# One decoder step on one core: block 4's threshold search moves to the second search, two PE steps among the Q chunks, masks 6 and 7 among the attention pairs

## The chip, the cores and the metric

The kernel runs on one core of a Trainium2 chip, as one program. The metric is the device time of one execution in microseconds (us), the median of the runs made. PE is the matrix engine (TensorE), DVE the vector engine, ACT the scalar engine, POOL GpSimd, SP the engine that only issues transfers.

## What is computed

One layer of a hybrid decoder over a prompt of 1024 tokens and 8 sample rows: one input projection, a causal pooling mixer, an attention in which each query sees only the 256 keys that an indexer scores highest, gates, an output projection and a feed-forward part. The part that the change concerns is the choice of the keys:

```python
def indexer_select(qi, wi, ki, q_pos, k_pos, n_top):
    s = jnp.einsum('bqhd,bld->bqhl', qi, ki) * IDX_DIM ** -0.5
    w = wi * IDX_HEADS ** -0.5
    score = jnp.einsum('bqh,bqhl->bql', w, jax.nn.relu(s))
    score = jnp.where((k_pos[None, :] <= q_pos[:, None])[None], score, -jnp.inf)
    return lax.top_k(score, n_top)[1]
...
idx = indexer_select(qb, qib, wib, ki, q_pos, k_pos, n_top)   # prompt: 8 blocks of 128 queries
idx = indexer_select(qi, wi, ki_all, q_pos, k_pos, n_top)     # sample: 8 rows, 2049 keys each
k_sel, v_sel = k[idx], v[idx]                                  # sample: from a paged cache
probs = softmax(where(valid, logits + bias, -inf))
```

## The kernel before

**How the top 256 are found.** Prompt block i (128 queries, one a partition) has 128(i+1) keys, so blocks 2 to 7 need a choice. Their scores lie in `SC`, as `scs[i]`. No list is made for them: a search of 32 rounds, one for each bit, finds the score of rank 256 of every query (`thr`). A round counts the scores at or above the trial value (`count`, L1391, one DVE instruction for each block) and corrects the bit in two small instructions (`update`, L1363 and L1365). `to_mask` (L1376) then turns the scores of a block into a mask that is added to its logits. For blocks 6 and 7 `late_mask` does the same in five steps.

**The sample rows** have 2049 keys each, spread over 16 lanes. A round of their search is a count (L1432), a transpose (L1436), a sum (L1438), a copy (L1440) and a transpose back (L1443). They need true lists, since their keys are fetched from the cache: after the search, ties are summed on PE (`sum_sample_ties`), then lanes (`sum_lanes`), ranks are turned (`turn_ranks`), three large one-hot tables are made on DVE (L1502 to L1504) and PE makes the list out of them (`list_keys`). DVE writes `list_i` (L1510), on which POOL issues 16 indirect transfers for the keys (L936) and 16 for the values (L946).

**Who searches what, and when.** Three searches run on DVE's one queue. The *early* one holds blocks 2 and 3: two rounds at a time are put wherever DVE would wait, 23 before the first search. The *first search* (loop at L1431) holds the sample rows and block 4 on DVE, and block 5 on ACT: `sign_round` (L1105) is a Sign with a sum of its output (L1107) and a rescaling (L1109), one round of it for each round of DVE. DVE's update waits for both. ACT issues its rounds between evacuations of the U and Q projection: `rounds_before(x)` of them ahead of chunk x. Then comes the *last search*, blocks 6 and 7, 32 rounds, five of them ahead of the sample softmax.

**PE's order** meanwhile: 24 chunks of the U and Q projection (`slab_chunk`, L574; chunk x is 8 matmuls of 128x344, two passes each), of which 12 to 23 are Q; the pooling matmuls (L633, 12); the projection of the pooling branch (L727, 24 chunks x of 4 matmuls), with the sample steps put ahead of certain chunks by the table `before` (L713); the sample values (L710); the gate projection (L748, 24 chunks in split precision); then the attention. POOL does the window sums of the mixer (L917 to L932) as soon as U is there, the split of x (L941), and the merges (L967).

**The attention** runs over 32 pairs n (block i = n // 4, two heads each). PE: logits of n+1, values of n-1, transposes of the probabilities of n. DVE: `row_min` of n+1 (logits plus mask, with the row's extreme), then half of the copies of the transposes; ACT the exponentials and the other copies; POOL adds mask and bias of the last 256 keys (`near_add`, L982). DVE's first `row_min` waits for the masks and for POOL's last merge.

Of the kernel before, what the change touches and what calls it, by code (L numbers as in the profile page):

```python
# [79 lines left out]
def decoder_layer(nc, x_prompt, x_sample, cache_k, cache_v, cache_idx_k, state_pool, page_table, ln1, w_in,  # L80
# [30 lines left out]
    with ExitStack() as outer:  # L111
# [49 lines left out]
        with ExitStack() as ctx:  # L161
# [222 lines left out]
            ROUNDS_AHEAD = 5  # L384
# [76 lines left out]
            def _(pe):  # L461
# [127 lines left out]
                def sum_sample_ties():  # L589
                    pe.wait_ge(sm_step, STEP["ties"])  # L590
                    pe.wait_ge(lanes_made, 1)
                    mm(ps[:, 6, 0:P + 2], same16[:, :, :].rearrange("p b r -> p (b r)"), seq[:, :], start=True, stop=True)
                    mm(ps[:, 6, 256:256 + P + 1], before16[:, :], seq[:, 0:P + 1], start=True, stop=True).then_inc(sm_made, 1)

# [27 lines left out]

                pe.wait_ge(poolw_in, 16)
# [4 lines left out]
                for g in range(NG):  # L628
# [10 lines left out]
                def sum_lanes():  # L639
                    pe.wait_ge(sm_step, STEP["gone"])  # L640
                    mm(ps[:, 6, 400:401], before16[:, :], gone[:, P - 1:P], start=True, stop=True).then_inc(sm_made, 1)

                def turn_ranks():
                    pe.wait_ge(sm_step, STEP["ranked"])
                    tr(ps[:, 6, 0:P], rank, ident[:, :])
                    mm(ps[:, 6, P:P + NB], near_rank.rearrange("p x r -> p (x r)"), fold16[:, :], start=True, stop=True).then_inc(sm_made, 1)
# [67 lines left out]
                before = {0: [sum_lanes], 1: [turn_ranks], 5: [list_keys], 8: [begin_sample_logits],  # L714
# [101 lines left out]
            def _(pool):  # L816
# [154 lines left out]
                for n in range(PAIRS):  # L971
# [8 lines left out]
                    if n % 4 == 0 and i >= FIRST_TOPK:  # L980
                        pool.wait_ge(mask_ready, i - FIRST_TOPK + 1)
# [5 lines left out]
            def _(act):  # L987
# [117 lines left out]
                def sign_round(r):  # L1105
                    act.wait_ge(thr_step, 2 * EARLY_ROUNDS + 2 * r)
                    A(at_least[:, 2, 0:lens[5]], scs[5], ACT.Sign, bias=thr[:, 2:3].bitcast(F32), scale=-1.0, accum_out=sign_sum[:, :]).then_inc(signs_counted, 1)  # L1107
                    act.wait_ge(signs_counted, 2 * r + 1)
                    A(cntB[:, 33:34], sign_sum[:, :], ACT.Identity, bias=half_len[:, :], scale=-0.5).then_inc(signs_counted, 1)  # L1109

                def rounds_before(x):
                    return min(32, max(0, (7 * x) // 4 - 1))
# [166 lines left out]
            def _(dve):  # L1279
# [68 lines left out]
                SAMPLE = 0  # L1348
                col_of = {4: 1, 5: 2, 2: 3, 3: 4, 6: 5, 7: 6}
# [54 lines left out]
                def pair_round(cols, blocks, r):  # L1404
                    for c, i in enumerate(blocks):
                        count(c, i, cntA[:, c:c + 1])
                    counts[0] += 2
                    dve.wait_ge(counted, counts[0])
                    update(cols, cntA[:, 0:2], BITS - 1 - r)
# [3 lines left out]
                def early_rounds(n):  # L1413
                    for r in range(early[0], min(early[0] + n, BITS)):
                        pair_round(slice(3, 5), (2, 3), r)
# [13 lines left out]
                FIRST = slice(SAMPLE, 3)  # L1429
                assert done[0] == 2 * EARLY_ROUNDS  # L1430
                for r, bit in enumerate(range(BITS - 1, -1, -1)):  # L1431
                    V.tensor_scalar(scum[:, 0:P + 1], SS[:, :], thrF[:, SAMPLE:SAMPLE + 1], None, ALU.is_ge, ALU.add,  # L1432
                                    accum_out=lane_cnt[:, 31:32]).then_inc(lane_step, 1)
                    count(0, 4, cntB[:, 32:33])
# [9 lines left out]
                    counts[0] += 2  # L1444
                    dve.wait_ge(counted, counts[0])
                    dve.wait_ge(signs_counted, 2 * r + 2)
                    update(FIRST, cntB[:, 31:34], bit)
# [34 lines left out]
                early_rounds(1)  # L1482
                dve.wait_ge(sm_made, SM["ranks_turned"])
# [31 lines left out]
                settle(slice(3, 5))  # L1515
# [9 lines left out]
                for k, i in enumerate((2, 3, 4, 5)):  # L1525
                    to_mask(k, i)

                dve.wait_ge(mask_ready, 4)
                for r in range(ROUNDS_AHEAD):
                    pair_round(slice(5, 7), (6, 7), r)  # L1530
# [17 lines left out]
                for r in range(ROUNDS_AHEAD, BITS):  # L1548
                    pair_round(slice(5, 7), (6, 7), r)
                settle(slice(5, 7))  # L1550
# [21 lines left out]
                for k, i in ((4, 6), (5, 7)):  # L1572
# [987 lines left out]
```

## Time and profile before

| | |
|---|---|
| median of 3 runs | 1624.27 us (1621.79 to 1626.20) |
| profiled execution | 1626.26 us, its span 1624.6 us |
| PE busy | 1554.4 us, 96% of the span |
| DVE busy | 946.4 us, 58% |
| POOL, ACT busy | 597.1 us, 559.4 us |
| mean granted PE clock | 0.984 |

Times of single instructions are counted from the start of the span. A timeline row gives the start, the time from first start to last end, the engine, the line, the operation, output and inputs with partitions and elements, and the count of merged instructions; in brackets the engine's idle time before it and what ended it. A windows row gives the stretch and its length, then busy time and count for each engine, the granted PE clock (1.00 is 2.4 GHz, 0.50 is 1.2 GHz), the share of time that the DMA engines were busy, and GB/s. The PE count of a matmul row has both passes of a float32 matmul in it.

### The profile page before, as it was taken

To read this page: it belongs to the slowest core of one execution; us is meant where nothing else is said; L and a number is where in the kernel's file an instruction comes from. 1 tells how busy PE (TensorE), PEld (TensorE's weight loads), DVE (VectorE), ACT (ScalarE), POOL (GpSimd) and SP (SyncE) were. 2 spreads that over 40 slices of the span, in tenths; PEclk is the share of its full clock that TensorE was granted. 3 is DMA by queue.
4 is the path that set the end of the run, shared out by engine and by line. 5 is a ranking of instruction groups with operands and counts; after the bars stand their busy time and mean duration, and the time that the engine had idled before them with its cause. 6 is when DMAs were issued, how large, how long until landed. Compare 5 with 4: busy or idle time off the path is not lost.

```text
span 1624.6 us, 25488 instructions
## 1 busy us (share of the span) xinstructions
PE 1554.4 (96%) x9345; PEld 1360.6 (84%) x9345; DVE 946.4 (58%) x2161; ACT 559.4 (34%) x1156; POOL 597.1 (37%) x546
## 2 busy tenths in 40 slices
PE   7998999979999988999999999999999999999997
PEld 4553466647997566999899899999999999999997
DVE  3215898897997665422536855554454555555546
ACT  2113364414423655322334514224223133242233
POOL 2101007365544321211121737336355264373450
PEclk9999999998898999999999999999999999999999
DMA  5531011033110001421011302102011021020103
GB/s 173 99 108 53 7 40 41 20 91 85 40 40 14 2 2 42 120 81 47 27 40 40 104 27 78 44 34 77 26 52 52 26 77 52 26 77 26 52 1 117
DMA packets 91041, 87.56 MB, mean 54 GB/s; under 512 B 17214, under 2 KB 81358, under 8 KB 90957
## 3 DMA queue, kind: packets, MB, share of 16 engines
q1 hardware_dynamic: 79591, 73.74, 14.8%
q0 software_dynamic: 3392, 9.97, 2.7%
q10 hardware_dynamic: 7982, 2.83, 0.7%
q8 instruction: 48, 0.79, 0.2%
q14 instruction: 28, 0.23, 0.0%
HBM read 78.30 MB, written 8.45 MB: 53 GB/s over the span
## 4 chain that ended last, share of the span: by engine, by line
PE 57%; DVE 1%; POOL 1%; issue 1%; ACT 0%; POOLq 0%; DVEq 0%
PE banks L1938 27%; PE banks L2035 15%; PE banks L108 13%; DVE yo L2512 0%; PE banks L1895 0%; PE banks L1876 0%; PE banks L2052 0%; POOL wL L2086 0%; ACT XH L2154 0%; POOL hnL_lo L2099 0%; DVE hnL_hi L2367 0%; POOL dL L2083 0%; POOL T4L L2099 0%; ACT sH L2147 0%; ACT resid L2151 0%
## 5 line engine op out<-in xcount | busy, mean ns | idle before, releaser
L2086 POOL TENSOR_TENSOR wL<-w_raw,wH 128x512 fp32r<-128x512 f32 x176 | 230.8, 1322 | 314.9 <-ACT wH L2197 313.8
L1938 PE MATMUL banks<-hnH,wH 128*128 128x344 f32 x704 | 225.8, 321 | 2.2 <-POOL wL L2086 0.8
L1938 PE MATMUL banks<-hnH,wL 128*128 128x344 f32 x704 | 224.7, 319 | 0.0
L2499 DVE TENSOR_TENSOR resid<-resid,banks 128x344 f32<-128x344 f32 x264 | 132.1, 512 | 96.7 <-PE banks L2035 96.7
L2035 PE MATMUL banks<-aH,dH 128*128 128x344 f32 x528 | 169.3, 321 | 0.0
L2035 PE MATMUL banks<-aH,dL 128*128 128x344 f32 x528 | 169.1, 320 | 0.0
L2035 PE MATMUL banks<-aL,dH 128*128 128x344 f32 x528 | 168.2, 319 | 0.0
L1391 DVE TENSOR_SCALAR_CACHE_REDUCE pta<-SC,thr 128x384 uint8<-128x384 f32 (+4 forms) x160 | 144.0, 930 | 2.2 <-POOL SC L867 0.2
L2197 ACT ACTIVATE wH<-w_raw 128x512 fp32r<-128x512 f32 x176 | 109.7, 627 | 73.1 <-PE banks L1938 40.4
L1938 PEld LDWEIGHTS banks<-hnH,wH 128*128 128x128 f32 x704 | 132.1, 188 | 3.2 <-issue 1.9
L1938 PEld LDWEIGHTS banks<-hnH,wL 128*128 128x128 f32 x704 | 132.3, 188 | 0.0
L108 PE MATMUL banks<-XH,sH 128*128 128x344 f32 x384 | 125.0, 326 | 2.7 <-DVE gated L2323 2.7
L108 PE MATMUL banks<-XH,sL 128*128 128x344 f32 x384 | 123.8, 322 | 0.0
L108 PE MATMUL banks<-XL,sH 128*128 128x344 f32 x384 | 123.8, 322 | 0.0
L2078 POOL TENSOR_TENSOR sL<-slab_raw,sH 128x1024 fp32r<-128x1024 f32 x16 | 38.4, 2404 | 214.0 <-ACT sH L2147 214.0
L1938 PE MATMUL banks<-hnL_lo,wH 128*128 128x344 f32 x352 | 112.5, 320 | 0.0
L1938 PE MATMUL banks<-hnL_hi,wH 128*128 128x344 f32 x352 | 112.3, 319 | 0.0
L574 PE MATMUL banks<-hT,big 128*128 128x344 f32 x384 | 112.1, 453 | 0.0
L2211 ACT ACTIVATE p<-banks 128x344 f32<-128x344 f32 x66 | 30.1, 455 | 237.9 <-PE banks L1938 237.9
L574 PEld LDWEIGHTS banks<-hT,big 128*128 128x128 f32 x384 | 72.6, 190 | 37.3
L2035 PEld LDWEIGHTS banks<-aH,dH 128*128 128x128 f32 x528 | 99.3, 188 | 0.0
L2035 PEld LDWEIGHTS banks<-aL,dH 128*128 128x128 f32 x528 | 99.2, 188 | 0.0
(393 smaller groups left out, 3522.7 us busy)
## 6 DMA issues: line engine op xcount, KB each, us to landing
w_raw<-in_w_gate_up_dram SPq DMA_DIRECT2D x22, 1024.0 KB, 5.0
d_raw<-in_w_down_dram SPq DMA_DIRECT2D x11, 1024.0 KB, 4.9
big<-in_w_in_dram SPq DMA_DIRECT2D x12, 512.0 KB, 3.9
W<-in_x_prompt_dram SPq DMA_DIRECT2D x8, 512.0 KB, 6.9
slab_raw<-in_w_in_dram SPq DMA_DIRECT2D x8, 512.0 KB, 4.1
x_nat<-in_x_prompt_dram SPq DMA_DIRECT2D x8, 512.0 KB, 3.7
slab_raw<-in_w_out_dram SPq DMA_DIRECT2D x8, 512.0 KB, 3.9
out_dram<-yo SPq DMA_DIRECT2D x8, 512.0 KB, 2.6
```

Of the source, the lines that this page charges most:

```text
L108: last = nc.tensor.matmul(out, w_cols(w, k), x_cols(x, k), start=(k == 0 and j == 0), stop=(k == nk - 1 and j == 2))
L574: last = mm(ps[:, x % 6, 0:CH], big[:, n % 2, k, :], hT[:, k, chunk(c)], start=k == 0, stop=k == KD - 1)
L1391: V.tensor_scalar(at_least[:, c, 0:lens[i]], scs[i], thrF[:, col_of[i]:col_of[i] + 1], None, ALU.is_ge, ALU.add, accum_out=into).then_inc( ...
L1938: last = mm(out, W_[w][s][:, i * P:(i + 1) * P], x_of(x)(i), start=start and i == 0 and j == 0, stop=stop and i == HALF - 1 and j == 2)
L2035: last = mm(ps[:, 4 + n % 4, 0:CH], D_[w][:, k, m * P:(m + 1) * P], A_[x][:, k, chunk(c)], start=k == 0 and j == 0, stop=k == 1 and j == 2)
L2078: gp.tensor_tensor(sL[:, i % 2, :], raw[:, i % 2, :], f32(sH[:, i % 2, :]), ALU.subtract).then_inc(slab_lo, 1)
L2086: gp.tensor_tensor(wL[s].rearrange("p (k n) -> p k n", k=HALF), quadrant(x, *HOME[name]), f32(wH[s]).rearrange("p (k n) -> p k n", k=HALF) ...
L2197: A(wH[n % 4].rearrange("p (k n) -> p k n", k=HALF), quadrant(x, *HOME[name]), ACT.Copy).then_inc(w_hi, 1)
L2211: A(to, ps[:, bank, 0:CH], ACT.Copy).then_inc(part_copied, 1)
L2499: V.tensor_tensor(resid[:, m, chunk(DOWN_ORDER[o])], resid[:, m, chunk(DOWN_ORDER[o])], ps[:, 4 + n % 4, 0:CH], ALU.add).then_inc(y_done, 1)
```

## The change

1. Block 4 leaves the first search, whose rounds are then the sample rows on DVE and block 5 on ACT, and joins blocks 6 and 7: `search_round` counts three blocks. Four rounds of that search (`ROUNDS_FIRST`) are put ahead of DVE's wait for the turned ranks, four (`ROUNDS_AHEAD`) ahead of the sample softmax, 24 behind it. The mask of block 4 is made at the end of that search.
2. ACT's `rounds_before(x)` becomes 2x - 2, so its last round is ahead of chunk 17 instead of 19.
3. On PE `sum_sample_ties` moves from the pooling matmuls to a place ahead of Q chunk 20, `sum_lanes` to one ahead of chunk 22, `turn_ranks` to one behind chunk 23; `list_keys` and `begin_sample_logits` move up by one chunk.
4. The five steps of each of the masks 6 and 7 move from ahead of the attention to the ends of pairs 16 to 25, one step a pair.

```diff
-            ROUNDS_AHEAD = 5
+            ROUNDS_FIRST, ROUNDS_AHEAD = 4, 4
+            MASKS_BEFORE = {2: 1, 3: 2, 4: 4, 5: 4, 6: 5, 7: 6}
+            LATE_FROM = 16
...
                 def sum_sample_ties():
                     pe.wait_ge(sm_step, STEP["ties"])
+                    pe.wait_ge(stT_evac, 1)
...
+                    if x == 20:
+                        sum_sample_ties()
+                    if x == 22:
+                        sum_lanes()
                     slab_chunk(x)
...
+                turn_ranks()
                 pe.wait_ge(poolw_in, 16)
...
-                    if g == 0:
-                        sum_sample_ties()
...
-                before = {0: [sum_lanes], 1: [turn_ranks], 5: [list_keys], 8: [begin_sample_logits],
+                before = {4: [list_keys], 7: [begin_sample_logits],
...
-                        pool.wait_ge(mask_ready, i - FIRST_TOPK + 1)
+                        pool.wait_ge(mask_ready, MASKS_BEFORE[i])
...
                 def rounds_before(x):
-                    return min(32, max(0, (7 * x) // 4 - 1))
+                    return min(32, max(0, 2 * x - 2))
...
-                col_of = {4: 1, 5: 2, 2: 3, 3: 4, 6: 5, 7: 6}
+                col_of = {5: 1, 2: 2, 3: 3, 4: 4, 6: 5, 7: 6}
...
-                def pair_round(cols, blocks, r):
+                def search_round(cols, blocks, r):
                     for c, i in enumerate(blocks):
                         count(c, i, cntA[:, c:c + 1])
-                    counts[0] += 2
+                    counts[0] += len(blocks)
...
-                    count(0, 4, cntB[:, 32:33])
...
                 early_rounds(1)
+                for r in range(ROUNDS_FIRST):
+                    search_round(SECOND, (4, 6, 7), r)
                 dve.wait_ge(sm_made, SM["ranks_turned"])
...
-                for r in range(ROUNDS_AHEAD):
-                    pair_round(slice(5, 7), (6, 7), r)
+                for r in range(ROUNDS_FIRST, ROUNDS_FIRST + ROUNDS_AHEAD):
+                    search_round(SECOND, (4, 6, 7), r)
...
-                settle(slice(5, 7))
+                settle(SECOND)
+                to_mask(3, 4)
...
-                for k, i in ((4, 6), (5, 7)):
-                    for step in range(5):
-                        late_mask(k, i, step)
...
+                    if LATE_FROM <= n < LATE_FROM + 10:
+                        late_mask(4 + (n - LATE_FROM) // 5, 6 + (n - LATE_FROM) // 5, (n - LATE_FROM) % 5)
```

How the instructions of an engine stand before and after, as lists in program order. PE from the Q chunks (`hT,big`; 8 to a chunk) over the pooling matmuls (`UD,I`) into the projection of the pooling branch (`UD,small`; 4 to a chunk), before:

```order
L574 MATMUL banks<-hT,big 128x344 x88
L633 MATMUL banks<-UD,I 128x344 x3
L592 MATMUL banks<-I,same 128x130
L593 MATMUL banks<-I 128x129
L633 MATMUL banks<-UD,I 128x344 x9
L641 MATMUL banks<-I 128x1
L727 MATMUL banks<-UD,small 128x344 x4
L645 MATMUL banks<-ident,I 128x128
L646 MATMUL banks<-fold,I 128x8
L727 MATMUL banks<-UD,small 128x344 x16
L651 MATMUL banks<-UD,W 128x128 x16
```

and changed:

```order
L576 MATMUL banks<-hT,big 128x344 x56
L595 MATMUL banks<-I,same 128x130
L596 MATMUL banks<-I 128x129
L576 MATMUL banks<-hT,big 128x344 x16
L600 MATMUL banks<-I 128x1
L576 MATMUL banks<-hT,big 128x344 x16
L604 MATMUL banks<-ident,I 128x128
L605 MATMUL banks<-fold,I 128x8
L650 MATMUL banks<-UD,I 128x344 x12
L733 MATMUL banks<-UD,small 128x344 x16
L657 MATMUL banks<-UD,W 128x128 x16
```

The sums of ties stand ahead of the last four Q chunks instead of behind three pooling matmuls, seven chunks behind the transposes of the state; the list stands four chunks into the projection instead of five.

DVE, one round of the first search, before:

```order
L1432 TENSOR_SCALAR I,lane_cnt<-I,thr 128x129
L1391 TENSOR_SCALAR pta,I<-SC,thr 128x640
L1436 STREAM_TRANSPOSE I<-lane_cnt 128x32
L1438 TENSOR_REDUCE lane_tot<-I 128x2
L1440 COPY I<-lane_tot 128x32
L1443 STREAM_TRANSPOSE I<-I 128x32
L1363 TENSOR_SCALAR rej<-I 128x3
L1365 SCALAR_TENSOR_TENSOR thr<-rej,thr 128x3
```

and changed:

```order
L1438 TENSOR_SCALAR I,lane_cnt<-I,thr 128x129
L1441 STREAM_TRANSPOSE I<-lane_cnt 128x32
L1443 TENSOR_REDUCE lane_tot<-I 128x2
L1445 COPY I<-lane_tot 128x32
L1448 STREAM_TRANSPOSE I<-I 128x32
L1369 TENSOR_SCALAR rej<-I 128x2
L1371 SCALAR_TENSOR_TENSOR thr<-rej,thr 128x2
```

The count of 640 scores is gone; the copy and the two updates stay.

DVE in the attention, changed, from the copies of pair 16 to those of pair 17 (an ISA row is the minimum over logits and mask):

```order
L1647 COPY pta<-banks 128x128 x2
L1628 TENSOR_TENSOR qT<-banks,ZR 128x4x128
L1565 TENSOR_SCALAR late,below<-SC,thr 128x896
L1601 ISA W,mn<-banks,SC 128x128
...
L1647 COPY I<-banks 128x128 x2
L1567 TENSOR_SCALAR late<-SC,thr 128x896
```

One step of a mask stands between the copies of a pair and the minimum of the pair after the next.

## Rows read from the trace of the kernel before

**Rows 1.** Windows view, every engine: PE, PEld, DVE, ACT, POOL, then clock, DMA.

```profile
250.00:300.00 50.00, 50.00 (x178) 33.02 (x177) 44.19 (x127) 21.65 (x50) 45.03 (x41) 1.00 0.11 23
```

**Rows 2.** Timeline of PE: the Q chunks 13 to 23, and the first pooling matmuls.

```profile
250.47 51.06 PE L574 MATMUL banks<-hT,big 128*128 128x344 f32 x176
302.37 1.97 PE L633 MATMUL banks<-UD,I 128*128 128x344 f32 x6 [0.84 <-issue]
```

**Rows 3.** Timeline of DVE: a round of the first search before POOL starts.

```profile
207.52 0.35 DVE L1432 TENSOR_SCALAR_CACHE_REDUCE I<-I,thr 128x129 f32<-128x129 f32 x1
207.79 0.88 DVE L1391 TENSOR_SCALAR_CACHE_REDUCE pta<-SC,thr 128x640 uint8<-128x640 f32 x1
208.59 0.21 DVE L1436 STREAM_TRANSPOSE I<-lane_cnt 128x32 f32<-128x32 f32 x1
209.52 0.17 DVE L1363 TENSOR_SCALAR rej<-I 128x3 int32<-128x3 f32 x1
209.92 0.35 DVE L1432 TENSOR_SCALAR_CACHE_REDUCE I<-I,thr 128x129 f32<-128x129 f32 x1
```

**Rows 4.** Timeline of ACT: the same round, and the restart of its rounds behind chunk 12.

```profile
207.52 0.94 ACT L1107 ACTIVATE pta<-SC,thr 128x768 uint8<-128x768 f32 x1 [0.98 <-DVE thr L1365]
208.58 0.30 ACT L1109 ACTIVATE I<-sign_sum,half_len 128x1 f32<-128x1 f32 x1
252.04 0.94 ACT L1107 ACTIVATE pta<-SC,thr 128x768 uint8<-128x768 f32 x1 [0.77 <-ACT I L1130]
```

**Rows 5.** Timeline of POOL and DVE: holds of DVE's small steps, and the search's last update.

```profile
253.11 2.82 POOL L921 TENSOR_SCALAR UD<-W 128x1023 f32<-128x1023 f32 x1
253.51 0.68 DVE L1363 TENSOR_SCALAR rej<-I 128x3 int32<-128x3 f32 x1 [3.22 <-ACT I L1109]
259.41 1.92 POOL L917 TENSOR_TENSOR W<-UD 128x1039 f32<-128x1039 f32 x1
259.57 1.78 DVE L1365 SCALAR_TENSOR_TENSOR thr<-rej,thr 128x3 int32<-128x3 int32 x1
301.27 0.16 DVE L1367 TENSOR_TENSOR thr<-rej,thr 128x3 int32<-128x3 int32 x1
```

**Rows 6.** Timeline of DVE and POOL: ranks read, end of the tables, list, first gather.

```profile
313.84 0.29 DVE L1498 CAST I<-banks 128x128 int32<-128x128 f32 x1
327.17 0.29 DVE L1507 TENSOR_TENSOR I<-banks,fold 128x128 f32<-128x128 f32 x1
328.77 2.67 POOL L936 DMA_INDIRECT W<-in_cache_k_dram,W  x1 [30.14 <-DVE W L1511]
```

**Rows 7.** Timeline of ACT and PE: behind the gathers of the keys.

```profile
353.27 1.16 ACT L1213 ACTIVATE Z<-banks 128x344 f32<-128x344 f32 x3 [19.23 <-remote]
354.97 1.11 PE L679 MATMUL banks<-ident,W 128*128 128x128 f32 x4 [3.84 <-ACT UD L1175]
```

**Rows 8.** Timeline of PE: 8 passes of 128x344 just behind the pause, and later.

```profile
356.28 3.55 PE L727 MATMUL banks<-UD,small 128*128 128x344 f32 x8 [0.20 <-DMA small<-in_w_pool_proj_dram]
362.85 2.48 PE L727 MATMUL banks<-UD,small 128*128 128x344 f32 x8
```

**Rows 9.** Timeline of DVE, PE and POOL: last search's end, masks 6 and 7, attention's start.

```profile
391.00 1.15 DVE L1391 TENSOR_SCALAR_CACHE_REDUCE pta<-SC,thr 128x896 uint8<-128x896 f32 x1
489.57 1.15 DVE L1557 TENSOR_SCALAR_CACHE_REDUCE late<-SC,thr 128x896 uint8<-128x896 f32 x1
504.35 1.22 DVE L1570 SCALAR_TENSOR_TENSOR SC<-late 128x1024 f32<-128x1024 uint8 x1
505.82 0.91 POOL L967 TENSOR_TENSOR Z<-Z,W 128x344 f32<-128x344 f32 x1 [2.85 <-ACT W L1246]
```

**Rows 10.** Timeline of DVE: one pair of block 4 or 5, copies and the next minimum.

```profile
570.64 0.29 DVE L1642 COPY I<-banks 128x128 f32<-128x128 f32 x1 [0.22 <-PE banks L778]
572.04 0.29 DVE L1642 COPY I<-banks 128x128 f32<-128x128 f32 x1 [1.11 <-PE banks L778]
572.80 0.42 DVE L1596 CUSTOM_DVE_ANT_0 W<-banks,SC 128x256 f32<-128x256 f32 x1 [0.35 <-PE banks L764]
```

More of the change, by code:

```diff
@@ L593, in sum_sample_ties, with sum_lanes, turn_ranks @@
                     mm(ps[:, 6, 256:256 + P + 1], before16[:, :], seq[:, 0:P + 1], start=True, stop=True).then_inc(sm_made, 1)
+                def sum_lanes():
+                    pe.wait_ge(sm_step, STEP["gone"])
+                    mm(ps[:, 6, 400:401], before16[:, :], gone[:, P - 1:P], start=True, stop=True).then_inc(sm_made, 1)
+                def turn_ranks():
+                    pe.wait_ge(sm_step, STEP["ranked"])
+                    tr(ps[:, 6, 0:P], rank, ident[:, :])
+                    mm(ps[:, 6, P:P + NB], near_rank.rearrange("p x r -> p (x r)"), fold16[:, :], start=True, stop=True).then_inc(sm_made, 1)
                 def transpose_state():
@@ L633, in _ @@
                         mm(ps[:, n % 4, 0:CH], poolw[:, g, :], Dp[:, g, c * CH:(c + 1) * CH], start=True, stop=True).then_inc(ap_ready, 1)
-                    if g == 0:
-                        sum_sample_ties()
                 pe.wait_ge(ap_evac, NG * NCH)
[L639 to L646, printed above, removed]
                 def list_keys():
@@ L1402, in score_unit @@
                         V.scalar_tensor_tensor(scs[i], src, w, scs[i], ALU.mult, ALU.add).then_inc(score_step, 1)
-                def pair_round(cols, blocks, r):
+                def search_round(cols, blocks, r):
                     for c, i in enumerate(blocks):
                         count(c, i, cntA[:, c:c + 1])
-                    counts[0] += 2
+                    counts[0] += len(blocks)
                     dve.wait_ge(counted, counts[0])
-                    update(cols, cntA[:, 0:2], BITS - 1 - r)
+                    update(cols, cntA[:, 0:len(blocks)], BITS - 1 - r)
                 early = [0]
@@ L1443, in _ @@
                     V.transpose(cntB[:, 0:32], lane_totT[:, :]).then_inc(counted, 1)
-                    counts[0] += 2
+                    counts[0] += 1
                     dve.wait_ge(counted, counts[0])
                     dve.wait_ge(signs_counted, 2 * r + 2)
-                    update(FIRST, cntB[:, 31:34], bit)
+                    update(FIRST, cntB[:, 31:33], bit)
                 settle(FIRST)
@@ L1514, in _ @@
                 early_rounds(BITS - early[0])
-                settle(slice(3, 5))
+                settle(slice(2, 4))
                 c = col_of[5]
@@ L1545, in _ @@
                 sample_step(V.tensor_scalar(new_prob, own_inv, E[:, TOPK:TOPK + 1], None, ALU.mult))
-                for r in range(ROUNDS_AHEAD, BITS):
-                    pair_round(slice(5, 7), (6, 7), r)
-                settle(slice(5, 7))
+                for r in range(ROUNDS_FIRST + ROUNDS_AHEAD, BITS):
+                    search_round(SECOND, (4, 6, 7), r)
+                settle(SECOND)
+                to_mask(3, 4)
                 def late_mask(k, i, step):
```

14 lines of the change are left out of this document (7 added, 7 removed).

## The prediction

> **What bounds the kernel now.** I read the windows view first. From 250 to 300 us PE is busy all the time at the full clock, DVE 44.2 of 50 us, POOL 45.0 [rows 1]: the reader is to see that PE has no gap during the Q chunks, so whatever makes PE wait there is paid at the end in full, unless a later wait swallows it. The timeline of PE gives the pace: 11 chunks in 51.06 us, 4.64 us each, so chunk 19 ends at 250.47 + 7 x 4.64 = 283.0 and chunk 23 at 301.5 [rows 2]. Next the timelines of DVE, ACT and POOL, to learn what sets the first search. In quiet a round takes 209.92 - 207.52 = 2.40 us, of which the count of block 4 is 0.80 us, from 207.79 to 208.59 [rows 3]. The search's last update stands at 301.27 [rows 5]: before, it ends with the Q chunks, and no PE instruction among them depends on it. Then come the ranks at 313.84, the list at 327.17 and the first gather at 328.77 [rows 6], and a pause that hangs on the gathers: ACT idles 19.23 us until 353.27 and PE gets on at 354.97 [rows 7]. From there PE is the bound up to the attention. That starts when three engines come together: DVE has its last mask at 504.35 + 1.22 = 505.6, POOL its last merge at 505.82 + 0.91 = 506.7 [rows 9].
>
> **The first search, shorter.** A quiet round loses 0.80 us on DVE, but now ACT's chain decides: Sign from 207.52, rescaling from 208.58 for 0.30 us, so 1.36 us [rows 4]; the two updates take 209.92 - 209.52 = 0.40 [rows 3], and 0.11 for the signal (253.40 to 253.51 at the round that waited for ACT [rows 5]): 1.87 us. Twenty rounds would need 37 us and be done by 243, or by 244.7 at the new pace of two rounds a chunk. There they stop: ACT must first copy the state and the last U behind chunk 12, and its next Sign stands at 252.04 [rows 4], which the change leaves where it is. So at 252.04 round 20 starts where round 18 started, and round 21 starts at 254.4. From then on POOL's window sums run, and DVE's small steps are held until a POOL instruction lets go: an update of 0.17 us takes 1.78, up to the end of the POOL row that began 0.16 us ahead of it [rows 5]. The copy and the updates are kept by the change, only a step that was never held goes.
>
> I price the 11 rounds left (21 to 31) by replaying the POOL rows: every copy or update that falls into a POOL tensor-tensor instruction ends with it, and in a POOL tensor-scalar one 1.05 us from its start (253.11 to 254.19) [rows 5]. The same replay with the old round puts the end of the twelve rounds from 256.83 at 301.46, where the trace has 301.27 + 0.2 [rows 5]. With the new round the starts are 256.3, 261.4, 264.7, 266.6, 271.9, 276.1, 278.0, 279.8, 284.8 and 291.2, and the end is **293.0**. Bounds: the mean hold before, (301.47 - 256.83) / 12 - 2.40 = 1.32 us, on 11 rounds of 1.87 gives 289.5; no gain a round at all (3.72 us) gives 295.3. I take the replay.
>
> **PE's new wait.** The ties come 0.75 us behind the search: 293.8. PE is at the door at 283.0. It waits **10.8 us** (7.3 to 13.1), and behind that wait stand four Q chunks, the pooling matmuls and everything else on PE. It also loses clock: behind the pause at 354.97 eight passes took 3.55 us against 2.48 later [rows 8]; the matmuls in front of them took 0.5 too much as well (1.11 against 0.60). I take 1.8 us, with 1.1 and 3.0 as ends. `sum_lanes` comes two chunks later, 9.3 us, while DVE needs 6.2 us and an early round for it: no wait. The moved matmuls (0.8, 0.25 and 0.45 us) are only in another place. So the Q chunks end at 301.5 + 10.8 + 1.8 + 0.7 = 314.8, the turned ranks at 315.2, and twelve pooling matmuls in 7.2 us (302.37 to 310.0 less the ties) at 322.4.
>
> **The list.** DVE gets the lanes at about 305, then three steps, one early round (1.72) and the four new rounds of three blocks. Such a round is 2.79 + 0.80 = 3.59 us, 14.4 for four: DVE is through at 322.1, no later than the pooling matmuls whose buffer the tables need, at 322.4. From there 8.1 us to the last table, as from 313.84 to 321.95, so 330.5. PE reaches its fourth projection chunk at 323.3 + 9.2 = 332.5, sums the list in 3.6, 336.1; 1.6 more to the first gather [rows 6]: 337.8, **9.0 us later** than 328.77. The early rounds between (5.2 us) are hidden.
>
> **From the gathers to the attention.** The gathers, the held signals of PE and the restart of rows 7 depend on the list, not on where the projection stands: PE would have its eleventh chunk done at about 364, the restart falls to 354.97 + 9.0 = 364.0. So the 3 us by which the projection is later than the list vanish, and the 9.0 stay. SP's loads behind `probs_turned` move with it. DVE: masks of blocks 2, 3 and 5 end at 363, four rounds at 380, then it waits for the sample logits (378.6 before, 387.6 now) and is free at 400.0 (391.00 [rows 9] + 9.0). Before, 27 rounds took 489.57 - 391.00 = 98.6 us, 3.65 each [rows 9]; now 24 rounds of 3.65 + 0.83 end at 507.5, and block 4's mask (4.9, as in the first place where it stood) at 512.6. POOL's last merge falls to 515.7. DVE is 3 us early, and the attention starts 9.0 us later. The 16.0 us of the masks 6 and 7 (489.57 to 505.6 [rows 9]) are gone from this place, but they were hidden: PE and POOL ended with them.
>
> **The masks between pairs.** Ten steps of 1.2, 0.7, 2.0, 1.4, 1.1 and 1.3, 0.7, 2.3, 1.5, 1.2 us. In a pair DVE idles 0.22, 1.11 and 0.35 us, 1.7 in all [rows 10]. What fits there is free; the two scans and the steps behind the output of a block stick out, about 0.5 us each. I take **2.5 us**; the ends are 0 (all fits) and 16 (nothing does), and it lies near 0 since the sum of the steps, 13.4 us, is below the idle time of ten pairs, 17. A step's copies are not what PE waits for first: that is ACT's copy.
>
> The Trainium skill, SBUF — State Buffer, Who interferes with whom, speaks against both places: it says that whichever of the two engines issues first keeps the shared port pair for its whole instruction, and that a DVE instruction with two SBUF inputs is also shut out by a GpSimd instruction that reads SBUF. The trace agrees with the hold and not with its length: DVE's update was free at 254.19 while POOL's instruction ran on to 255.93. By the rule the replay would end the old search at 306.3, 4.8 us later than it did.
>
> **The sum.** 9.0 + 2.5 = 11.5 us. Against the profiled execution: 1626.26 + 11.5 = 1637.8. The runs' median is 2 us below that execution, so 1624.27 + 11.5 = 1635.8, **1636**. A measurement of this kernel can tell about 0.3% from no change, 4.9 us.
>
> **The rivals.**
> - *PE does not wait (0.10).* If the search were over by 282.3, 11 rounds of 2.53 us, the ties would be there for chunk 20. The list would then hang on PE alone: 301.5 + 0.7 + 0.4 + 7.2 = 309.8 for the pooling matmuls, so it comes some 3.5 us earlier, and with 2.5 for the masks the total is -1: 1623. For it speaks the quiet round of 1.87; against it the mean hold of 1.32 us.
> - *The projection absorbs the wait (0.09).* If the pause of rows 7 is not tied to the gathers but to a place in the program, PE runs through where it stood before. Of the 12 us only 2 to 4 stay, +5 with the masks: 1629.
> - *Faster (0.06).* The same pause breaks up altogether, since the burst of gathers now meets PE at chunk 4 and not at chunk 7, with more evacuations already behind ACT. PE lost about 10 us there (5 of slow issue, 3.84 of waiting [rows 7], the clock). It decides if PE's signals come through within 5 us of being raised; with no wait at chunk 20 the sum is -3.5 - 10 + 2.5 = -11: 1613.
> - *The masks are not hidden (0.06).* Each step delays the next minimum, which delays exponentials, transposes and PE: 9.0 + 13 to 16, 1648.
> - *Whole-instruction holds (0.03).* If a POOL tensor-scalar held DVE to its end, as it did not at 254.19, the replay of the new search would end at 300.5, PE would wait 18.3 us and the total be +19: 1643. This is the length that the Trainium skill's page gives, named above.
>
> My forecast has 0.66. Its own range is +6 (wait 7.3, clock 1.1, masks 0) to +19 (wait 13.1, clock 3.0, masks 6), 1630 to 1643. The range for 8 in 10 reaches down to the absorbed wait and to half of the case without one, and up over the whole-instruction case: 1624 to 1644. Faster by over 0.3%: the 0.06 of that rival and 0.01 of the first. Within: 0.09 and 0.04 of the absorbed case. Slower: the rest, 0.80.
>
> **What would show it.** PE idle for about 11 us just ahead of the ties' matmuls at 283, the granted clock below 1.00 behind it, the Q chunks ended at about 315. DVE's first search ended at 293 with rounds of 1.87 us before 245 and an idle DVE from there to 252. The first gather at 338, ACT's long idle time ended at about 362. DVE idle ahead of the sample logits for some 7 us, and 2 to 3 us ahead of the attention. Pairs 18 and 23 (the scans) longer by about 1 us than their neighbours. I am wrong if the search ends before 283, if ACT's pause shrinks, or if DVE is the last to come to the attention.

## The result, and the profile after

The changed kernel takes 1635.47 us in the median of five runs (1632.53 to 1641.15), the kernel before 1624.27 (1621.79 to 1626.79): a ratio of 1.0075, 95% interval 1.0049 to 1.0101. A second measurement of the same kernel (e10 below) gave 1640.9 against 1626.87: 1.0085, 1.0071 to 1.0100. It is slower, by three quarters of a per cent; the forecast of 1636 lies on the first median and 2.3 us below what the second adds to 1624.27 (14.0 us).

The profiled execution is the fastest of its five: 1632.53 us, span 1630.5. Two things of the clock must be taken out before its times are compared. The transposes of the state begin at 248.98 us, at 249.62 in the profile before; in all thirteen profiles of this study they begin either there (248.9 to 249.8) or at 251.9 to 252.7. The granted clock ahead of them differs with that: from 128 to 140 us it was 1.00 here, 0.86 in the profile before and 0.72 in the second profile of before (e11), and e7 had 1.00 there but 0.88 from 178 to 206 us. So times below are often counted **from the state** (PE's row `small` 120x120 behind chunk 12). The second thing comes at the sample values, below.

PE among the Q chunks, the timeline that answers to [rows 2]; columns are start, duration, engine, line, operation, and in brackets the idle time before it and what ended it:

```profile
248.98 0.58 PE L610 MATMUL banks<-ident,small 120*128 120x120 f32 x4
249.84 32.55 PE L576 MATMUL banks<-hT,big 128*128 128x344 f32 x112
293.49 0.80 PE L595 MATMUL banks<-I,same 128*128 128x130 f32 x2 [11.10 <-DVE I L1457]
294.51 11.44 PE L576 MATMUL banks<-hT,big 128*128 128x344 f32 x32
305.92 9.50 PE L576 MATMUL banks<-hT,big 128*128 128x344 f32 x32
316.16 7.18 PE L650 MATMUL banks<-UD,I 128*128 128x344 f32 x24 [0.50 <-issue]
```

The wait is there, 11.10 us, and the two chunks behind it took 11.44 us, those after them 9.50: 1.9 us of clock, and 0.6 more in the two ties matmuls (1.02 us to the start of chunk 20, 0.45 in e1, where the clock was full). The windows view shows the same where [rows 1] had a full PE and a clock of 1.00:

```profile
250.00:300.00 50.00, 38.90 (x128) 25.30 (x128) 43.36 (x111) 19.27 (x46) 45.04 (x41) 0.86 0.13 27
```

DVE and POOL, for [rows 3, 5]: two counts of the sample in the quiet part, then a copy and an update under POOL, the next round's copy under the same scaling, then the last update.

```profile
208.19 0.35 DVE L1438 TENSOR_SCALAR_CACHE_REDUCE I<-I,thr 128x129 f32<-128x129 f32 x1
210.05 0.35 DVE L1438 TENSOR_SCALAR_CACHE_REDUCE I<-I,thr 128x129 f32<-128x129 f32 x1
260.78 1.92 POOL L923 TENSOR_TENSOR W<-W 128x1037 f32<-128x1037 f32 x1
261.61 1.12 DVE L1445 COPY I<-lane_tot 128x32 f32<-128x32 f32 x1
262.78 2.78 POOL L927 TENSOR_SCALAR UD<-W 128x1021 f32<-128x1021 f32 x1
263.01 0.83 DVE L1369 TENSOR_SCALAR rej<-I 128x2 int32<-128x2 f32 x1
264.93 0.68 DVE L1445 COPY I<-lane_tot 128x32 f32<-128x32 f32 x1
291.69 0.16 DVE L1373 TENSOR_TENSOR thr<-rej,thr 128x2 int32<-128x2 int32 x1
```

A quiet round takes 1.86 us. The copy of 0.18 us ends with POOL's addition (262.73, 262.70); the update ends at 263.84, 1.06 us behind the start of POOL's scaling, which itself runs to 265.56. The next round's copy begins 2.15 us into that scaling and is held too: 0.68 us instead of 0.18, up to 265.61, where the scaling ends. The list and the gathers, for [rows 6], and the restart, for [rows 7, 8]:

```profile
323.64 0.29 DVE L1505 CAST I<-banks 128x128 int32<-128x128 f32 x1 [0.51 <-PE banks L650]
337.17 0.29 DVE L1514 TENSOR_TENSOR I<-banks,fold 128x128 f32<-128x128 f32 x1 [0.26 <-PE banks L657]
338.78 2.67 POOL L942 DMA_INDIRECT W<-in_cache_k_dram,W  x1 [40.78 <-DVE W L1518]
359.53 0.46 ACT L1219 ACTIVATE Z<-banks 128x344 f32<-128x344 f32 x1 [15.03 <-remote]
364.52 1.12 PE L685 MATMUL banks<-ident,W 128*128 128x128 f32 x4 [2.28 <-ACT UD L1181]
365.49 4.92 PE L733 MATMUL banks<-UD,small 128*128 128x344 f32 x8
389.23 0.16 DVE L1540 TENSOR_SCALAR W<-banks 128x1 f32<-128x1 f32 x1 [9.90 <-PE banks L694]
```

The ranks are read 9.8 us later than before, the first gather comes 10.0 later (10.65 from the state), the sample logits 10.6 later. And yet the attention starts only 3.8 us later, for [rows 9]:

```profile
401.58 0.88 DVE L1397 TENSOR_SCALAR_CACHE_REDUCE pta<-SC,thr 128x640 uint8<-128x640 f32 x1
498.00 0.88 DVE L1385 TENSOR_SCALAR_CACHE_REDUCE pta<-SC,thr 128x640 uint8<-128x640 f32 x1
509.65 0.91 POOL L973 TENSOR_TENSOR Z<-Z,W 128x344 f32<-128x344 f32 x1 [2.85 <-ACT W L1252]
511.43 0.29 DVE L1613 CUSTOM_DVE_ANT_0 W<-banks,small 128x128 f32<-128x128 f32 x1 [7.68 <-POOL small L988]
```

The 24 rounds take 96.4 us, 4.02 each, and block 4's mask is done at 503.75. The missing 6 us lie at the matmuls of the sample values, which this execution ran at the full clock. PE's rows of this execution, then of the second profile of the same kernel (e10), each with the last transposes ahead of them, then a windows view of PE (busy time, count, granted clock, DMA share, GB/s) of each:

```profile
404.74 0.63 PE L704 MATMUL banks<-ident,big 128*128 128x128 f32 x4 [0.57 <-ACT I L1191]
406.02 3.76 PE L716 MATMUL banks<-I,W 128*128 128x64 f32 x32 [0.55 <-ACT W L1196]
410.07 3.79 PE L716 MATMUL banks<-I,W 128*128 128x64 f32 x32
```

```profile
405.89 1.03 PE L704 MATMUL banks<-ident,big 128*128 128x128 f32 x4 [0.56 <-ACT I L1191]
407.58 7.06 PE L716 MATMUL banks<-I,W 128*128 128x64 f32 x32 [0.44 <-ACT W L1196]
415.18 7.09 PE L716 MATMUL banks<-I,W 128*128 128x64 f32 x32
```

```profile
400.00:410.00 10.00, 7.65 (x54) 1.00 0.38 95
410.00:420.00 10.00, 9.41 (x66) 1.00 0.26 65
```

```profile
400.00:410.00 10.00, 7.70 (x37) 0.80 0.20 55
410.00:420.00 10.00, 10.00 (x47) 0.50 0.40 104
```

The same 32 matmuls take 3.8 us at a granted 1.00 (2.4 GHz) and 7.1 at 0.50 (1.2 GHz). The clock of e10 fell at 406.0 us; PE's rows and gaps in the 16 us ahead of that are those of the first profile to within 0.02 us, 1.15 us later. The profile before had the low level there (6.72 and 7.09 us). The first comparison of profiles is thus between a lucky execution and an ordinary one. The runs without a profile have only their mean granted clock, and it goes the same way: three of the first five runs have 0.986 to 0.988 and took 1632.5 to 1635.5 us, the other two 0.982 and 1640.0 and 1641.2; of the six of e10 one has 0.986 and 1635.7 us, five have 0.980 to 0.983 and 1640.9 to 1643.2. No profile shows where the clock of these runs fell, but the first median is most likely that of a lucky execution.

In the pairs, DVE's scan of block 6 and the next pair's first minimum, for [rows 10]:

```profile
571.19 0.29 DVE L1647 COPY pta<-banks 128x128 f32<-128x128 f32 x1 [1.11 <-PE banks L784]
571.40 2.02 DVE L1570 TENSOR_TENSOR_SCAN late<-late 128x896 f32<-128x896 bf16 x1
573.33 0.40 DVE L1601 CUSTOM_DVE_ANT_0 W<-banks,SC 128x256 f32<-128x256 f32 x1
```

Where 0.76 us lay between copy and minimum, 2.14 lie now. From one pair's first minimum to the next, the two with scans grew by 0.8 (5.63 for 4.84) and 1.7 us (7.01 for 5.35), those with a step behind a block's output by 1.05 (7.31 for 6.26), 0.5 and 0.9; three others shrank by 0.3 to 0.8, three stayed within 0.1, and the sum is +3.4.

### The profile page after: what moved, and what is told of

It is laid out like the page before. It is cut to its first block, busy times and chain, and to the rows that moved or that the text cites. A ratio compares the mean times of both kernels' runs of the same rounds, so it can differ in the third digit from the quotient of the medians.

```text
span 1630.5 us, 25488 instructions
## 1 busy us (share of the span) xinstructions
PE 1549.4 (95%) x9345; PEld 1352.1 (83%) x9345; DVE 935.7 (57%) x2161; ACT 558.9 (34%) x1156; POOL 595.6 (37%) x546
## 3 DMA queue, kind: packets, MB, share of 16 engines
q1 hardware_dynamic: 79591, 73.74, 14.5%
## 4 chain that ended last, share of the span: by engine, by line
PE 56%; DVE 1%; POOL 1%; issue 1%; ACT 0%; POOLq 0%; DVEq 0%
PE banks L1945 27%; PE banks L2042 15%; PE banks L108 13%; DVE yo L2519 0%; PE banks L1902 0%; PE banks L1883 0%; PE banks L2059 0%; POOL wL L2093 0%; ACT XH L2161 0%; POOL hnL_lo L2106 0%; DVE hnL_hi L2374 0%; POOL dL L2090 0%; POOL T4L L2106 0%; ACT sH L2154 0%; ACT resid L2158 0%
## 5 line engine op out<-in xcount | busy, mean ns | idle before, releaser
L1397 DVE TENSOR_SCALAR_CACHE_REDUCE pta<-SC,thr 128x1024 uint8<-128x1024 f32 (+2 forms) x160 | 141.6, 930 | 2.2 <-POOL SC L873 0.2
```

Source lines behind the costliest of these rows:

```text
L1397: V.tensor_scalar(at_least[:, c, 0:lens[i]], scs[i], thrF[:, col_of[i]:col_of[i] + 1], None, ALU.is_ge, ALU.add, accum_out=into).then_inc( ...
```

## The experiments

Profiles of all runs, in us; the first two columns are counted from the state, the third from the attention's start to DVE's last inverted sum (in e6 and e9 DVE's lateness lies in it), and the last is each median less that of the kernel before in the same measurement.

| run | first gather | gather to attention | attention | sample values, first 32 | median, against before |
|---|---|---|---|---|---|
| before | 79.15 | 177.9 | 136.5 | 6.7 | |
| e11, before again | 79.12 | 177.8 | 136.6 | 6.6 | |
| changed | 89.80 | 171.7 | 139.9 | 3.8 | +11.2 |
| e10, changed again | 90.25 | 179.4 | 140.0 | 7.1 | +14.0 |
| e1 late sums | 86.38 | 177.7 | 138.8 | 7.1 | +11.7 |
| e2 late sums, one round | 76.02 | 179.1 | 138.7 | 7.1 | +0.9 |
| e3 thin sums | 75.91 | 179.0 | 138.6 | 7.1 (second 32) | +1.7 |
| e4 ties at 18 | 99.16 | 170.2 | 140.0 | 3.8 | +19.8 |
| e5 only masks | 79.10 | 178.0 | 138.8 | 5.6 | +2.2 |
| e6 masks ahead | 88.64 | 177.8 | 139.4 | 5.6 | +12.2 |
| e7 rounds 0, 8 | 89.92 | 178.1 | 138.7 | 7.1 | +15.0 |
| e8 mask 6 ahead | 76.01 | 178.8 | 137.2 | 7.1 | +0.9 |
| e9 only block 4 | 79.00 | 171.3 | 153.3 | 3.8 | +10.9 |

**Is the search held by POOL? e3_thin_sums.**

```diff
+  THIN = 24
...
-  did(gp.tensor_tensor(pool_tmp[:, b, lo:16 + SEQ], src[:, lo:16 + SEQ], ...
+  did(gp.tensor_tensor(pool_tmp[:, b, lo:16 + THIN], src[:, lo:16 + THIN], ...
...
-  mm(ps[:, n % 4, 0:CH], poolw[:, g, :], Dp[:, g, c * CH:(c + 1) * CH], ...
+  mm(ps[:, n % 4, 0:CH], poolw[:, g, :], U[:, g, 16 + c * CH:16 + (c + 1) * CH], ...
```

(The scaling and the subtraction behind the sums are cut to `THIN` in the same way. The kernel leaves out the window means, so its outputs are not those of the layer; it serves for its times alone.)

> The changed kernel with POOL's window sums cut to 24 columns each and the pooling matmuls reading the unsummed values (the window means are left out). Theory (POOL's instructions hold DVE's small steps): the twelve rounds behind ACT's restart at 252 take 1.9 to 2.0 us each instead of 3.3, the first search ends at 276 to 278, PE meets no wait at chunk 20 (283), Q chunks end at 302, DVE reads the ranks at 310, first gather 325, total 14 us below the changed kernel, about 1621. Rival (ACT's evacuations of the Q chunks slow its Sign passes, or PE's traffic does, and POOL has no part): the rounds stay above 2.8 us, the search ends after 285, and PE still waits.

The same round and the same instructions as above, without the holds, and the ranks:

```profile
260.75 0.35 DVE L1439 TENSOR_SCALAR_CACHE_REDUCE I<-I,thr 128x129 f32<-128x129 f32 x1
261.61 0.18 DVE L1446 COPY I<-lane_tot 128x32 f32<-128x32 f32 x1
262.61 0.35 DVE L1439 TENSOR_SCALAR_CACHE_REDUCE I<-I,thr 128x129 f32<-128x129 f32 x1
309.68 0.29 DVE L1506 CAST I<-banks 128x128 int32<-128x128 f32 x1 [0.49 <-PE banks L650]
```

The rounds behind 253 take 1.86 us (one of them 1.92), the last update is at 273.57, PE passes chunk 20 without a wait. The first gather comes 13.9 us earlier, from the state, than in the changed kernel. That POOL's work makes the rounds long is shown, and with it that the wait at chunk 20 is the end of the search. The total, 1627.09 (1.0008 of before, 0.9994 to 1.0022), is +1.7 against before: 9.5 us below the changed kernel's first measurement and 12.4 below its second, each against its own before. 1621 was 6 us too low, since the first profile's full clock had been taken for a property of the kernel: e3 has the low one, and from the state to the end it is 14.5 us shorter than e10 and 6.4 shorter than the first profile.

**Does PE's wait set the list? e4_ties_at_18, e7_rounds_0_8, e1_sums_late, e2_sums_late_r1.** First the same wait begun two chunks earlier:

```diff
-                    if x == 20:
+                    if x == 18:
                         sum_sample_ties()
-                    if x == 22:
+                    if x == 20:
                         sum_lanes()
```

> The changed kernel with the ties summed ahead of Q chunk 18 instead of 20 and the lanes ahead of 20 instead of 22. Theory: the ties are ready at 293.5 whatever PE does, PE is at the door at 273.7 and waits 19.8 us instead of 10.5; 6 chunks stand behind the wait instead of 4, so the Q chunks end at 324, the pooling matmuls at 333 and the first gather at 348, 9.3 us later than in the changed kernel (plus up to 2 us of clock): total 1645 to 1647. Rival (PE's time in the Q chunks has slack against the list, which hangs on DVE): first gather within 2 us of 338.8, total under 1638.

```profile
297.17 0.80 PE L595 MATMUL banks<-I,same 128*128 128x130 f32 x2 [20.30 <-DVE I L1457]
336.74 0.29 DVE L1505 CAST I<-banks 128x128 int32<-128x128 f32 x1 [9.73 <-PE banks L650]
```

The ties come at the same time (44.45 us from the state, 44.51 in the changed kernel), the wait is 20.30 us, the first gather 9.4 us later, DVE now idle 9.73 us ahead of the ranks. A microsecond of PE's wait is a microsecond of the list. The total, 1645.23 (1.0124, 1.0104 to 1.0144), lies in the expected range; the profiled execution had the full clock at the sample values. Next, `ROUNDS_FIRST, ROUNDS_AHEAD = 0, 8` in place of 4, 4:

> The changed kernel with the four rounds of blocks 4, 6 and 7 that stood ahead of the list moved behind the masks of blocks 2, 3 and 5. Theory (PE's wait at chunk 20 sets the list, the rounds are hidden under the pooling matmuls): DVE idles 14 us more ahead of the ranks, the first gather stays within 1 us of its 89.8 us behind the transposes of the state, DVE comes to the sample logits still 0 to 2 us early or up to 5 late without moving them: total 1634 to 1638. Rival (the rounds delay the list): first gather 5 to 14 us earlier, total under 1631.

```profile
327.44 0.29 DVE L1505 CAST I<-banks 128x128 int32<-128x128 f32 x1 [14.85 <-PE banks L650]
```

The 14.3 us of rounds became idle time, and the first gather stayed (89.92 for 89.80): they are hidden, as long as PE waits. The total, 1641.09, is 3 us above the expected range, which lies around the changed kernel's first median, and equals that of e10. DVE came about 4 us late to the sample logits (54.7 us behind the first gather for 50.5); the attention did not start later for it. Now the wait taken away by a later place:

```diff
-                    if x == 20:
+                    if x == 23:
                         sum_sample_ties()
-                    if x == 22:
-                        sum_lanes()
...
-                turn_ranks()
+                sum_lanes()
...
+                    if g == 1:          # behind the sixth pooling matmul
+                        turn_ranks()
```

> The changed kernel with the ties summed ahead of Q chunk 23 instead of 20, the lanes behind the last Q chunk and the ranks turned behind the fourth pooling matmul; all else as changed. Theory (PE's wait for the ties is what made the list late): PE reaches chunk 23 at about 297, the ties are there since 293, so no wait and no slower clock; Q chunks end at 302, pooling matmuls at 310. DVE gets the lanes at 302 and still needs 17 us (three steps, an early round, four rounds of three blocks), so it reads the ranks at 319 where the changed kernel read them at 323.6; first gather 334, 5 us earlier than 338.8, and the total 5 us below the changed kernel, about 1630 (+6 against before). Rival (the place in the program or ACT's and POOL's work sets the list, not PE's wait): first gather stays within 1 us of 338.8 and the total near 1635.

(The expectation says fourth; the ranks are turned behind the sixth.)

```profile
321.89 0.29 DVE L1505 CAST I<-banks 128x128 int32<-128x128 f32 x1
330.06 6.49 PE L657 MATMUL banks<-UD,W 128*128 128x128 f32 x32 [7.44 <-DVE W L1511]
```

PE's wait is gone, but the list comes only 3.4 us earlier from the state, not 5: PE, now early, stood 7.44 us at its next door, the sum of the list ahead of projection chunk 4, and did it in 6.49 us instead of 3.73, at a granted clock of 0.53 from 325 to 336 us. The median, 1637.1 (1.0066, 1.0046 to 1.0087), is +11.7 against before, 0.5 above the changed kernel's first measurement and 2.3 below its second; by itself it decides nothing. The two profiles with the same clock at the sample values (e1 and e10) differ by 5.5 us from the state to the end. With one round ahead of the list instead of four (1, 6):

> As e1, and of the four rounds of blocks 4, 6, 7 ahead of the list only one stays there, the other three go behind the masks of blocks 2, 3 and 5, where DVE idled 9.9 us. Theory: without PE's wait the four rounds are no longer hidden; with one, DVE is through at 308, ahead of the pooling matmuls (310), so the ranks are read at 310 and the first gather falls to 325, 4 us earlier than in the kernel before (328.8). DVE ends its masks at about 494, 8 us ahead of the attention. The masks between the pairs keep their 3.4 us, so the total is 0 to -1 against before: 1624. Rival (the rounds are hidden anyway): first gather as in e1, 334, total 1630.

```profile
313.44 0.29 DVE L1505 CAST I<-banks 128x128 int32<-128x128 f32 x1 [1.68 <-PE banks L648]
328.58 2.67 POOL L942 DMA_INDIRECT W<-in_cache_k_dram,W  x1 [26.98 <-DVE W L1518]
```

The ranks are read 60.9 us from the state (74.7 in the changed kernel, 64.2 before), the first gather 3.1 us earlier than before, the total 1626.3, a ratio of 1.0005 (0.9992 to 1.0017). So the four cases are: with PE's wait the first gather comes at 89.8 us from the state with four rounds ahead of the list and at 89.9 with none (e7); without the wait at 86.4 with four rounds (e1) and at 76.0 with one. The list's loss is PE's wait at chunk 20, together with the rounds that only fit under it; without both, the shorter search does bring the list forward.

**What are the masks worth, and who needed them moved? e5_only_masks, e6_masks_ahead, e9_only_block4, e8_mask6_ahead.** The kernel before with part 4 of the change alone:

```diff
-                for k, i in ((4, 6), (5, 7)):
-                    for step in range(5):
-                        late_mask(k, i, step)
...
+                    if 16 <= n < 26:
+                        late_mask(4 + (n - 16) // 5, 6 + (n - 16) // 5, (n - 16) % 5)
```

> The kernel before with nothing changed but the masks of blocks 6 and 7, which go between the attention pairs 16 to 25. Theory (steps that don't fit into DVE's idle time of a pair delay the pairs): +3.4 us, of it 2.1 between the ends of blocks 3 and 4, 1.5 between those of 4 and 5 and none behind; the attention starts where it did, DVE idles some 16 us ahead of it: total 1628 to 1629. Rival (the masks' 16 us were the bound ahead of the attention and the +3.4 is bought with a gain there): the attention starts earlier, total 1624 or less.

The attention starts 257.06 us from the state, 257.07 before; the ends of blocks 3 to 6 lie 21.79, 23.60 and 23.71 us apart (19.72, 22.08, 23.92 before), the sum +3.4. About 1 us came back in the first block, so +2.3 stays in the profile. The medians have +2.2 (ratio 1.0008, 0.9997 to 1.0020), an interval that includes no change. The attention did not start earlier, so the masks had not been its bound in the kernel before. The reverse edit, in the changed kernel:

> The changed kernel with the masks of blocks 6 and 7 ahead of the attention again. Theory: DVE has 7.7 us to spare there (14 where TensorE's clock drops behind the sample values) and the masks take 16.0, so the attention starts 2 to 8 us later and the pairs lose their 3.4: total between -1.5 and +5 against the changed kernel, 1634 to 1641. Rival (DVE has time enough, the move of the masks was a plain loss): total 3.4 below the changed kernel, 1632.

1638.31 (1.0081, 1.0068 to 1.0094), +12.2 against before: 1.0 above the changed kernel's first measurement, 1.8 below its second. The pairs lost their 3.4 us, and the first inverted sum came 3 us late, DVE being the last at the door. With the ordinary clock the trade is about even. Block 4 alone, the rest as before; the diff is against the changed kernel:

```diff
-            ROUNDS_FIRST, ROUNDS_AHEAD = 4, 4
+            ROUNDS_FIRST, ROUNDS_AHEAD = 0, 5
...
(sums, list and masks at the places of the kernel before)
```

> The kernel before with block 4 alone moved: out of the first search, and into all 32 rounds of blocks 6 and 7 behind the masks; sums, list and masks stand where they stood before. Theory: the first search ends at 293 instead of 301.5, which helps nothing (DVE waits for PE's sums), the first gather stays within 1 us of 79.2 us behind the transposes of the state; DVE's 27 rounds behind the sample values take 4.05 instead of 3.65 us, block 4's mask 5, so DVE ends its masks at 521.7 instead of 505.6 and the attention waits 15 us for it: total +15 against before, 1641. Rival (the shorter search brings the list forward, or DVE's rounds cost less beside less work of POOL): first gather 3 us earlier or more, total +8 or less.

```profile
378.57 0.16 DVE L1537 TENSOR_SCALAR W<-banks 128x1 f32<-128x1 f32 x1 [6.05 <-PE banks L691]
516.51 1.22 DVE L1575 SCALAR_TENSOR_TENSOR SC<-late 128x1024 f32<-128x1024 uint8 x1
518.30 1.41 POOL L985 TENSOR_TENSOR small<-SC,big 128x256 f32<-128x256 f32 x2 [15.55 <-DVE mn L1613]
```

The shorter search moved nothing (79.00 us for the first gather), DVE's masks ended 12 us later than before, POOL idled 15.55 us for it. +10.9 instead of +15: the rounds took 3.97 us, not 4.05, and the masks of blocks 6 and 7, without POOL's last holds, 13.4 us instead of 16.0. Last, an attempt to beat both: e2 with the mask of block 6 and the first step of block 7's ahead of the attention, the other four in pairs 23 to 26.

```diff
+                for step in range(5):
+                    late_mask(4, 6, step)
+                late_mask(5, 7, 0)
                 dve.wait_ge(mask_ready, 4)
...
-                    if LATE_FROM <= n < LATE_FROM + 10:
-                        late_mask(4 + (n - LATE_FROM) // 5, 6 + (n - LATE_FROM) // 5, (n - LATE_FROM) % 5)
+                    if 23 <= n < 27:
+                        late_mask(5, 7, n - 22)
```

> e2 (late sums, one round ahead of the list) with the mask of block 6 and the first step of block 7's ahead of the attention, and the four other steps between pairs 23 to 26. Theory: 9.7 us of steps go into the 11.5 us that DVE idled there in e2, so the attention starts where it did in e2; between the pairs the first eight steps cost 3.4 us in e2 and those of block 6's pairs none, so 3.1 to 3.4 us are gained: 1623, 2 to 3 us below the kernel before. Rival (steps between pairs 23 to 26 cost as much as the others, or the two engines' steps ahead of the attention hold each other): 1625 to 1627.

From the state to the end its profile is 3.1 us shorter than that of e2 and 1.4 to 2.9 shorter than the two of before. The medians do not show it: 1627.0 against 1626.08, 1.0008 (0.9999 to 1.0016), at the end of the rival's range; why is open. No version here beat the kernel before.

**How much of the first profile was luck? e10_after_again, e11_before_again.** Both without an edit.

> The changed kernel unchanged, for a second profile. Theory (in the first profile TensorE's clock kept its full level behind the sample values, which it did in two of ten profiles, and in no other with the same wait and the same place): first gather 89.8 us behind the transposes of the state as before, the matmuls of the sample values take 7.1 us instead of 3.8 for 32, the attention starts 178 us behind the first gather instead of 171.7, median against before between +11 and +15. Rival (the full clock there belongs to this kernel): 3.8 us again and 171.7.

> The kernel before unchanged, for a second profile. Theory: the start of the transposes of the state differs from run to run by up to 3.7 us (249 or 252 to 252.7) through the clock in the 250 us ahead, whatever the kernel; counted from there, the first gather is at 79.2 and the attention at 257.1 within 0.7 us. Rival (the later start belongs to the changed kernels): 249.6 again.

The rows of e10 stand above: 7.06 us for the sample values, 179.4 from the first gather to the attention. Before again had its state at 252.40, the gather at 79.12 and the attention at 256.96 from there. From the state to the end the changed kernel takes 1389.6 us with the low level at the sample values and 1381.5 with the full one, the kernel before 1373.4 and 1374.9, both with the low one. The full level occurs in three of thirteen profiles: the first of the changed kernel, e4, and e9, where PE's order is that of the kernel before.

## Why the prediction held, and where its sizes were off

- *The first search.* Right. Quiet round 1.86 (1.87 said), and with the 0.64 us that this execution was ahead, the eleven rounds under POOL began at 254.4, 256.7, 261.4, 264.7, 266.9, 272.0, 276.1, 278.0, 279.9, 284.8 and 289.0; the replay had the last at 291.2 and the others within 0.4. The end, 292.7 so counted, was put at 293.0. e3 shows that POOL's work and nothing else made these rounds long. The steps end as the replay assumed, 1.05 us into a scaling and with the end of an addition, but for one case that the replay had not: a copy that begins over 2.1 us into a scaling is held to its end (254.64 and 264.93), and these two holds are the 0.4 and 0.3 us that the replay's 256.3 and 266.6 lack. The Trainium skill, SBUF — State Buffer, Who interferes with whom, has the lock last for the whole instruction. For additions the rows agree; for the scaling at 262.78 (2.78 us long) only at its two ends, as DVE was free at 263.84 and held again from 264.93 to 265.61.
- *PE's wait.* Right: 11.10 us for 10.8, and e4 and e2 show it to be the cause. *The clock behind it* was mis-sized: 2.5 us here for 1.8, and not the same in each run (from the state, the first gather spreads from 88.64 to 90.25 over the four profiles with this wait). The turned ranks and the start of the pooling matmuls cost 0.3 us more than said.
- *The list.* The term that missed: +9.0 said, +10.65 measured and, in the second profile of each kernel, +11.1. It missed in what stands ahead of the ranks, which were read at 323.64 (324.3 with the lead) instead of 322.4; from there 15.1 us to the gather, 15.4 said. That the rounds are hidden was right, by e7.
- *From the gathers to the attention.* That all of it stays was right (gather to sample logits 49.9 before, 50.5 after), but only e10 shows it to the end: 11.1 us at the gather, 12.7 at the attention. In the first profile 6 us went with the full clock at the sample values, which the prediction didn't know to be a matter of chance. ACT's long idle time ended at 359.5, not 362, with no effect on PE's restart at 364.5 (364.0 said); in e10 it ended at 364.4. The prediction named a shorter pause of ACT as a sign of being wrong: it was 15.03 us in the first profile, for 19.23 before, but PE's restart and the sample logits kept their distance to the gather, and in e10 it was 18.87.
- *DVE ahead of the attention.* The side was right, the size was not: 7.7 us of idle time in the first profile and 15.1 in e10 instead of 2 to 3. The rounds took 4.02 us where 3.65 + 0.83 = 4.48 had been added: a round of before has 2.79 us of work and 0.86 of POOL's holds, one of now 3.59 and 0.43, so the holds were not to be carried over round by round.
- *The masks.* 2.5 said, 3.4 in the pairs; the places were right, the two scans and the steps behind an output. e5 gives 2.2 for this part alone.
- *The sum.* 11.5 was low, and that it fell on the first median (+11.2) is in part luck: that median is most likely one of a lucky execution, whose clock hid what two terms lacked. The terms measured, 10.65 or 11.1 for the list and 3.4 for the masks, add up to 14.1 to 14.5, and e10's medians give 14.0. In the second profiles 12.7 at the attention and 3.4 make 16.1, and they differ by 16.2 from the state to the end. The low end of the forecast's own range does not follow from its terms either: a wait of 7.3, a clock of 1.1 and no masks give +4.8, not +6.
- *The rivals.* PE did wait; the projection absorbed nothing; the pause stayed; holds of the whole instruction are out (search end 292, not 300).

## What to carry to other kernels

A step that one engine makes for another belongs where its input is ready, not where its reader would like it: PE's two small matmuls, put ahead of their input in a queue without slack, made PE wait 11 us, a later place took the wait away. Work that is hidden under a wait is hidden by that wait only: the four rounds cost the list nothing with PE's wait (e7), and three of them 10 us without it (e1, e2), so the later place alone gave the list only 3.4 us back. And compare profiles from a common event, and the clock stretch by stretch, before a difference between two executions is explained.

## What the runs showed of the hardware

- The clock of the same stretch of the same program differs between executions: the 64 narrow matmuls of the sample values ran at 1.00 in one profile of the changed kernel and at 0.50 in the other, 6.6 us apart, behind rows of PE that are the same to 0.02 us. Other such places lie ahead of 250 us, where the start of the state's transposes spread by 3.8 us over thirteen profiles.
- A POOL scaling of 1021 elements (2.78 us) holds DVE's small steps at its two ends: one that began 0.23 us into it went on 1.05 us after its start, one that began at 2.15 us only at its end, and in between, copies and updates that began 1.0 to 1.8 us into a scaling of 1017 or 1021 elements ran at their usual 0.16 to 0.18 us. An addition of as many elements let them go only at its end.
- Once the 16 indirect gathers had begun, ACT went idle for 15 to 19 us, until 20.8 us (first profile) or 23.8 to 24.6 us (the others) behind the first gather, whether the list stood ahead of projection chunk 4 or 5; the sample logits came 49.0 to 51.0 us behind the first gather wherever DVE waited for them. What holds the signals was not found.
